# Chained products with their 512-column matmuls ahead of their 256-column ones, and the two ends of the projection stage put in another order

**Profiler page.** One profiled execution on the slowest core, in us unless ns is written; L12 is line 12 of the kernel. 1 busy time (PEld: TensorE's weight loads), 2 busy tenths in 40 slices (PEclk: granted clock), 3 DMA queues, 4 the chain that ended last, 5 costly groups with the idle time before them and its releaser, 6 DMA issues.

```text
span 2670.8 us, 36596 instructions
## 1 busy us (share of the span) xinstructions
PE 2636.8 (99%) x13460; PEld 2236.8 (84%) x13460; DVE 2100.4 (79%) x2383; ACT 1276.3 (48%) x1779; POOL 346.9 (13%) x297
## 2 busy tenths in 40 slices
PE   8999999999999999999999999999999999999998
PEld 6888888888888888878888888888888888888887
DVE  7888887665654467876999999999999888886534
ACT  7544544343343344553555555555555444444422
POOL 0000000221103340000222222222222000000000
PEclk9999999999999999999999999999999999999999
DMA  7343433543436896353343443443447664544323
GB/s 263 137 140 119 146 131 131 166 136 126 134 103 209 257 339 238 126 189 146 130 162 141 149 176 127 159 170 122 174 156 270 253 215 177 207 167 156 139 98 111
DMA packets 194453, 447.01 MB, mean 167 GB/s; under 512 B 20134, under 2 KB 54174, under 8 KB 191774
## 3 DMA queue, kind: packets, MB, share of 16 engines
q1 hardware_dynamic: 152560, 355.61, 37.9%
q10 hardware_dynamic: 37614, 77.72, 8.0%
q0 software_dynamic: 4160, 12.06, 1.5%
HBM read 363.49 MB, written 81.85 MB: 167 GB/s over the span
## 4 chain that ended last, share of the span: by engine, by line
PE 91%; DVE 3%; issue 2%; DMA 2%; ACT 1%; SPq 1%; POOL 0%; DVEq 0%; POOLq 0%; ACTq 0%
PE bank L2802 29%; PE bank L2804 15%; PE bank L2964 6%; PE bank L2966 6%; PE bank L2967 6%; PE bank L2684 5%; PE bank L2686 5%; PE bank L2685 5%; PE bank L2916 3%; PE bank L2918 3%; PE bank L2917 3%; SPq L654 1%; PE bank L2717 1%; PE bank L3029 0%; ACT w_hi L1065 0%
## 5 line engine op out<-in xcount | busy, mean ns | idle before, releaser
L2802 PE MATMUL bank<-act_both,w_hi 128*128 128x512 f32 x1920 | 683.9, 399 | 0.0
L2804 PE MATMUL bank<-act_both,w_lo 128*128 128x256 f32 x1920 | 539.2, 281 | 0.0
L2802 PEld LDWEIGHTS bank<-act_both,w_hi 128*128 128x128 f32 x1920 | 360.8, 188 | 90.1
L2804 PEld LDWEIGHTS bank<-act_both,w_lo 128*128 128x128 f32 x1920 | 362.7, 189 | 0.1
L2802 PE MATMUL bank<-d,w_hi 128*128 128x512 f32 x960 | 344.8, 399 | 0.0
L2804 PE MATMUL bank<-d,w_lo 128*128 128x256 f32 x960 | 269.6, 281 | 0.0
L1727 DVE TENSOR_TENSOR w_lo<-w_raw,w_hi 128x1024 fp32r<-128x1024 f32 x144 | 177.2, 1263 | 114.2 <-ACT w_hi L1065 112.7
L1065 ACT CAST w_hi<-w_raw 128x1024 fp32r<-128x1024 f32 x146 | 148.5, 1053 | 242.4 <-PE bank L2918 92.3
L2964 PE MATMUL bank<-w_hi,xop 128*128 128x512 f32 x560 | 218.1, 389 | 2.0 <-DVE acc L2514 1.1
L2802 PEld LDWEIGHTS bank<-d,w_hi 128*128 128x128 f32 x960 | 180.4, 188 | 45.0
L2967 PE MATMUL bank<-w_hi,xop 128*128 128x512 f32 x560 | 217.9, 389 | 0.0
(11 more groups left out here) (345 smaller groups left out, 5799.5 us busy)
## 6 DMA issues: line engine op xcount, KB each, us to landing
w_a_even<-w_ffn_in SPq DMA_DIRECT2D x80, 512.0 KB, 5.0
xop<-xop_dram SPq DMA_DIRECT2D x35, 1024.0 KB, 11.1
w_raw<-w_in SPq DMA_DIRECT2D x64, 512.0 KB, 4.6
w_a_odd<-w_ffn_in SPq DMA_DIRECT2D x60, 512.0 KB, 5.5
w_a_even<-w_in SPq DMA_DIRECT2D x40, 512.0 KB, 5.7
xop_dram<-h_sums ACTq DMA_DIRECT2D x20, 1024.0 KB, 5.9
o_a_odd<-w_ffn_pieces SPq DMA_DIRECT2D x40, 512.0 KB, 7.5
o_a_even<-w_ffn_pieces SPq DMA_DIRECT2D x39, 512.0 KB, 6.3
```

What stands on the lines that cost most here:

```text
L2802: nc.tensor.matmul(out.rearrange("p (a t) -> p a t", a=2), w_hi[:, slot, k], parts, start=j < 2 and k == 0, stop=False, skip_group_check=True)
L2804: last = nc.tensor.matmul(out[:, 0:S], w_lo[:, slot, k], parts[:, 0], start=False, stop=k == HALF - 1, skip_group_check=True)
```

**Starting point.**

| | before |
|---|---|
| median of three runs | 2665.46 us (2664.48 to 2666.14) |
| profiled execution, its own time | 2672.71 us |
| its span | 2670.8 us |
| mean granted TensorE clock | 0.997 of full speed |
| TensorE matmuls busy | 2636.8 us, 99% of the span |
| VectorE busy | 2100.4 us, 79% |
| ScalarE busy | 1276.3 us, 48% |
| chain of waits that ended last | TensorE 91%, of it the chained product's 512-column matmuls 29% and its 256-column ones 15% |
| one 512-column matmul of the chained product (L2802) | 399 ns, of an ordinary unit (L2684 to L2686) 390 to 396 ns |
| one weight load of the 256-column matmuls (L2804) | 189 ns, overlapping the matmuls |
| one split of half a weight block on VectorE (L1727) | 1263 ns |

**Task.**

```python
xn = rmsnorm(h, g_pre_mix)
proj = xn @ w_in                      # q, k, v of both branches, two gates
ya = neighbourhood_attention(qa, ka, va, rpb) @ w_branch_a
yb = gqa_attention(qb, kb, vb) @ w_branch_b
mix = (sigmoid(gate_a) * ya + sigmoid(gate_b) * yb) @ w_out
h = h + rmsnorm(mix, g_post_mix)
g, u = split(rmsnorm(h, g_pre_ffn) @ w_ffn_in, 2)
h = h + rmsnorm((silu(g) * u) @ w_ffn_out, g_post_ffn)
h = h + rmsnorm(sigmoid(h @ w_ple_gate) * (p_l @ w_ple), g_ple)
```

**Patch.** In `chained_product` the eight 512-column matmuls of a product are issued first, and then its eight 256-column ones. The weights, tokens, bank and number of matmuls are the same.

At the head of the projection ScalarE no longer waits for the fourth gate's read before it copies the first chain's bank: the wait asks for three counts in place of five, and the store of the fourth gate comes after the fourth product's copy. VectorE splits the weights of product 3 and adds the sum for product 4 ahead of four splits of tokens and of the fourth gate's read. TensorE waits for all four reads at product 1 of the second pair, which is the first to use that bank, in place of product 3 of the first.

At the tail, on both engines, the split of the second unit behind the pairs comes after the last pair's ends and after the second scaling of x, and not in the last two products' turns.

```diff
@@ scalar
-            store_first_gate(3)
 
             for p in range(GATE_PAIRS):
                 for j in range(PRODUCTS):
                     act.wait_ge(op_done, p * PRODUCTS + j + 1)
                     if p == 0 and j == 0:
-                        act.wait_ge(unit_read, GATE_UNITS + 1)
+                        act.wait_ge(unit_read, 3)
                     keep_chain(p, p, j, p == 0 or p == 1 and j == 0, 0, (pair_out, p))
...
-                    else:
-                        split_hi(N_ATT + j4 // 2, j4 // 2, j4 % 2)
+                    elif j4 < 2:
+                        split_hi(N_ATT, 0, j4)
                     if p == 0 and j < 4:
                         diff_high(12 + j)
+                    if p == 0 and j == 3:
+                        store_first_gate(3)
...
             store_pair(GATE_PAIRS - 1, GATE_PAIRS % 2)
-
+            for half in range(2):
+                split_hi(N_ATT + 1, 1, half)
@@ vector
             product_low(0, 0, 2, H_GATES)
+            product_low(0, 0, 3, H_GATES)
+            weight_sum(0, 0, 4, H_GATES)
             for w in range(8, 12):
                 diff_low(w)
             first_gate(3)
-            product_low(0, 0, 3, H_GATES)
-            weight_sum(0, 0, 4, H_GATES)
...
-                    else:
-                        split_lo(N_ATT + j4 // 2, j4 // 2, j4 % 2)
+                    elif j4 < 2:
+                        split_lo(N_ATT, 0, j4)
...
+            for half in range(2):
+                split_lo(N_ATT + 1, 1, half)
@@ tensor
                 for k in range(HALF):
-                    parts = both_parts(j, k)
-                    nc.tensor.matmul(out.rearrange("p (a t) -> p a t", a=2), w_hi[:, slot, k], parts,
+                    nc.tensor.matmul(out.rearrange("p (a t) -> p a t", a=2), w_hi[:, slot, k], both_parts(j, k),
                                      start=j < 2 and k == 0, stop=False, skip_group_check=True)
-                    last = nc.tensor.matmul(out[:, 0:S], w_lo[:, slot, k], parts[:, 0], start=False,
+                for k in range(HALF):
+                    last = nc.tensor.matmul(out[:, 0:S], w_lo[:, slot, k], both_parts(j, k)[:, 0], start=False,
                                             stop=k == HALF - 1, skip_group_check=True)
...
-                    if p == 0:
-                        if j == 3:
-                            pe.wait_ge(unit_read, GATE_UNITS + 1)
-                        if j in (1, 2, 4, 6):
-                            pe.wait_ge(d_lo_ready, {1: 4, 2: 8, 4: 12, 6: 16}[j])
+                    if p == 0 and j in (1, 2, 4, 6):
+                        pe.wait_ge(d_lo_ready, {1: 4, 2: 8, 4: 12, 6: 16}[j])
+                    if p == 1 and j == 1:
+                        pe.wait_ge(unit_read, GATE_UNITS + 1)
```

**After the run.** The kernel now needs 0.69% less time.

| | before | after |
|---|---|---|
| median | 2665.46 us (five runs, 2664.48 to 2672.01) | 2649.15 us (five runs, 2648.97 to 2652.09) |
| span of the profiled execution | 2670.8 us | 2647.3 us |
| mean granted clock | 0.997 | 0.999 |

The medians differ by 16.3 us, a ratio of 0.9939; the ratio on record is 0.9931 (95% interval 0.9917 to 0.9944). The two profiled spans differ by 23.5 us, and that these numbers are not the same turns out to matter.

A forecast was written before the change was run, and what follows sets the result against it. The prediction took TensorE to bound the kernel wherever the change acts; 22 us from the product order, 3 us at the head and 2 us at the tail sum to 27 us less, 2639 us, range 2626 to 2661 us.

The forecast's parts named there:

- the product order, counted at 22 us: Chained products: grouping like matmuls removes an alternation cost of about 6.5 ns a step over 3360 steps, 22 us less.
- the two ends, counted at 5 us: Projection's head and tail: shortening TensorE's waits of 4.0 and 3.7 us gives 3 us and 2 us.
- TensorE bounds the kernel, so a faster chain shows in full: Wherever the change acts, TensorE is the bound; all 22 us lie on the end-setting path if other engines keep pace.
- A step would be 0.3467 us once like follows like, 22 us less over 3360 steps: Chained products: one 512- plus one 256-column matmul takes 0.2267 plus 0.12 us, against 0.3532 us alternating.
- The alternation costs the same wherever chains run: The 6.5 ns a step, read in the feed-forward stretch, is applied to all 420 products of eight steps.
- The head gives 3 us: Projection's head: TensorE's 4.0 us wait for product 2 goes, VectorE gives some back before product 6; 3 us counted.
- The tail gives 2 us: Projection's tail: TensorE waits 3.7 us for x's second scaling; two splits of about 1.2 us move away, 2 us counted.
- The other side: eight 256-column matmuls in a row would expose their weight loads, 2870 us: Chained products: 3360 weight loads would cost 69 ns more each, giving about 2870 us; slower overall had chance 0.07.
- the cost stay with the operands: Chained products: alternation's cost belongs to the operands and stays, only the ends gain, time about 2660 us.

The follow-up runs named there:

- two groups of four: The changed kernel with each product issued as four 512-column, four 256-column, four 512-column, four 256-column matmuls; one run, 2654.63 us.
- runs of sixteen: The changed kernel with products 2, 4 and 6 of a pair issuing their 256-column matmuls first; 2647.66 us, ratio 0.9921.

**Why the prediction was right, and where its sum was off.**

The forecast was 2639 us, between 2626 and 2661 us, faster with a chance of 0.80; the time is 2649.15 us against 2665.46 us. Direction and range held, and so did the paths on which the gain was sought. The terms of the sum were off in opposite ways: the product order, counted at 22 us, brought about 6 us against the kernel before as it mostly runs, and the two ends, counted at 5 us, brought about 10 us. That the time lies in the range owes something to this luck; it left the gain at 16.3 us in place of 27 us.

The gain has two causes, read between a second trace of the kernel before that took 2664.36 us, close to its median, and the trace after, whose spans differ by 15.3 us. The larger is the two ends of the projection, 9.9 us, where TensorE no longer waits for 4 us at a time and keeps its full clock; the other is the product order, 6.1 us net. By stage, 8.65 us are the forty feed-forward pairs (793.14 to 784.49 us), where the new product order does away with the slow pace of alternating 512- and 256-column matmuls; 5.6 us are the unit at the projection's tail (17.45 to 11.86 us), and 4.3 us its first two pairs, order and head together (45.97 to 41.63 us), and 0.6 us stages that the change leaves alone. Against that, the projection's other 126 products take 2.5 us more (349.44 to 351.96 us), the last stages 0.9 us, and the start 0.5 us. The parts changed alone bear this out. With the product order changed alone, the forty pairs took 784.63 us and the first two pairs still 45.94 us, so the 4.3 us there are the head's; when the ends were added to it, the first two pairs and the tail's unit lost 10.0 us and the other chains nothing. The time then went from 2659.87 to 2649.15 us, on two chips.

**TensorE bounds the kernel, so a faster chain shows in full.** This held. With VectorE busy for 98% of the feed-forward windows, TensorE never idled, and with the ends already changed the order inside the products brought 12.9 us (2662.03 to 2649.15 us, on two chips), 13.3 us by the stages of their traces (0.5, 4.2 and 8.65 us for the first two pairs, the other 18 and the forty); the 4.2 us are there because the 18 pairs ran at the longer of two paces before, of which more below.

**A step would be 0.3467 us once like follows like, 22 us less over 3360 steps.** This step failed in its size. The forecast took the pace of long uniform runs for groups of eight. In groups of eight a step takes 0.3491 us (2.793 us a product): the 256-column matmuls do run at 0.12 us, but the first five 512-column ones behind them start 233, 236, 228, 232 and 231 ns apart before they settle at 227. With two groups of four a product took 2.807 us, with runs of sixteen 2.785 us, so, with groups of four and more, the cost goes with the number of switches and not with the operands. That leaves 4.2 ns a step of the 6.5 forecast, and only where the alternating chain ran at its longer pace.

**The alternation costs the same wherever chains run.** This did not hold. The forecast read it in the feed-forward stretch and applied it to all 420 products. In the second trace of the kernel before, the projection's alternating chain ran at 0.3467 us a step, the very pace that the forecast hoped to reach, with steps of 350 and 343 or 344 ns; in the first trace it ran at 0.3533 us, with 349, 350 and 361. Against the first, groups of eight save 4.2 us over those 126 products; against the second they cost 2.5 us. So with the product order changed alone, the kernel took 2659.87 us, only 6.5 us under the kernel before beside it (2666.35 us), though its forty pairs had gained 8.5 us; and with the ends changed alone 2662.03 us, 4.3 us under it, in a trace whose projection ran at the longer pace. This is why the medians of the parts, 6.5 and 4.3 us, do not add up to the whole. The nineteen executions of the kernel before fall into eleven from 2663.2 to 2667.4 us and eight from 2670.8 to 2674.0 us, with medians of 2665.2 and 2672.5 us, and one of the twelve with the ends alone lies 7.1 us under their median. If these groups are the two paces, which fits the 6.7 us between the traces but was traced in three executions only, then like is set against like: the ends bring 10.2 us (2665.2 to 2655.0 us) or 10.4 us (2672.5 to 2662.0 us), the order 5.3 us (2665.2 to 2659.9 us), and the sum is the whole within 1 us.

**The head gives 3 us.** The wait was read rightly: ScalarE's copy, held by the fourth gate's read, released product 2, which starts at 61.57 us in place of 65.14 us. Some came back, as forecast: 1.8 us of waits are left at products 2, 4 and 6, all for VectorE, which is busy for 15.00 of 15 us there. With the ends alone changed the first two pairs took 42.11 us in place of 45.08 us, 3.0 us less. Against the second trace of the kernel before, which lost more to the lower clock there, the whole change brought 4.3 us.

**The tail gives 2 us.** It gave 5.6 us (17.43 to 11.86 us). The whole 3.7 us wait went. The other 1.8 us is the term that the forecast left out at both ends: behind its wait TensorE ran at the lower of its two clock levels for a while. Before, windows of 20 us at the tail and of 15 us at the head had a mean granted clock of 0.91 and of 0.89 (first trace) or 0.77 (second), after it is 1.00 in both. The rows of the tail in the first trace show the idle time, the full clock still held, and then the lower one, by the steps from start to start:

```profile
465.95 0.50 PE L2836 MATMUL bank<-act_both,w_hi 128*128 128x512 f32 x1 [3.72 <-DVE act_both L2005]
...
466.75 0.40 PE L2836 MATMUL bank<-act_both,w_hi 128*128 128x512 f32 x1
466.98 0.39 PE L2837 MATMUL bank<-act_both,w_hi 128*128 128x512 f32 x1
...
467.46 0.63 PE L2836 MATMUL bank<-act_both,w_hi 128*128 128x512 f32 x1
467.89 0.63 PE L2837 MATMUL bank<-act_both,w_hi 128*128 128x512 f32 x1
```

0.23 us from one matmul to the next became 0.43 us after 1.5 us of work. So a wait of 4 us on the critical path cost 5.5 to 7.5 us here. Waits of 1.0 us and less at the head of the changed kernel had the full clock behind them. The Trainium skill ("TensorE: Matmul & The Clock Gate", section Terms) puts the cost of a throttled stretch at its length times the share of the clock that is withheld. The traces agree: 20 us at 0.91 are 1.8 us, and 5.6 us less 3.7 us of waiting are 1.9 us.

**The other side: eight 256-column matmuls in a row would expose their weight loads, 2870 us.** It did not happen; they start 0.12 us apart with loads recorded at 190 ns, as the attention score had shown. Nor did the cost stay with the operands, which would have left only the ends: the forty pairs, with the same operands, went from 793.14 to 784.49 us.

What stays open: what sets an alternating chain to one pace or the other, why a strict alternation at the shorter pace pays nothing for its switches while groups do, and why 512-column matmuls start late behind 256-column ones. The runs show all three, and no cause was tried. What is seen of the first is that in the second trace of the kernel before the longer pace gave way to the shorter one as the clock came back to full behind the head's wait; in the first trace the same return left the longer one. The 0.9 us more in the last stages are not explained either.

**What to carry to other kernels.**

Where TensorE is the bound, try matmuls of like width together, and judge the gain by start-to-start steps at the group length that you will really have, since each switch from the narrow to the wide group is paid anew; measure first which pace the alternating chain runs at, since against its shorter one groups of eight lost 2.5 us here and against its longer one they won 4.2 us. Price a wait of some microseconds on TensorE's path at its own length plus the lower clock behind it: here waits of 2.1 to 4.3 us had 1.6 to 3.4 us of lost clock behind them. Before a change of half a per cent is credited to one part, compare stage by stage between at least two traces of the kernel before: here one stage of an unchanged kernel differed by 6.7 us between two executions.

**What the runs showed of the hardware.**

- A strict alternation of 512- and 256-column matmuls, each with its own weight load, has two steady paces at full clock and with no wait: 346.7 and 353.3 ns a pair. In each trace a pace, once taken, held through the 126 products of the projection. The shorter one is the pace of uniform runs (226.7 and 120 ns).
- A 512-column matmul starts 226.7 ns after another one, but 230 ns on the mean within eight that follow 256-column ones; a switch costs about 20 ns a product (2.793 us against 2.773 us at the pace of uniform runs), and two of them, in groups of four, 34 ns (2.807 us).
- The Trainium skill ("TensorE: Matmul & The Clock Gate", section Back-to-back issue gap) gives an isolated gap of the columns divided by 2.4 plus 2.5 ns, about 216 ns for 512 columns and 109 ns for 256, as an estimate from its formula. The trace differs: 226.7 and 120 ns in this kernel, whose matmuls each load weights of their own and are fp32r. The measurement decides.
- Recorded lengths of TensorE's matmuls show the two paces poorly: a 512-column matmul of those 126 products is 393.5 against 398.7 ns long on the mean, and over the whole kernel 397 against 399 ns, since most chains ran at one pace in both traces. The count of matmuls in a window shows them plainly (1732 against 1700 in 300 us).
